# A two-layer hybrid attention and mixture-of-experts block on one core: the experts' rows go to a DRAM table and are fetched per token

## Chip, core and metric

One core of a Trainium2 chip (trn2). The metric is the device time of the program in microseconds. Kernels are compared with one another on the same chip, and "span" is the time from the first to the last instruction of one profiled execution.

## The reference, cut to what matters

256 tokens of width 1024 go through two layers. Layer 0 mixes with an mLSTM and a block attention, layer 1 with a compressed, a selected and a window attention; after each mixer comes the same routed feed-forward network, which is where the change lies:

```python
def hier_moe(x, w_g, b_g, w_e, b_e, w1, w3, w2):
    ...
    w_top = jax.nn.softmax(top_v, axis=-1) * g_w
    eid = g_top[:, None] * MOE_EXPERTS_PER_GROUP + top_i      # 2 of 16 experts for each token
    combine = jnp.einsum('tk,tke->te', w_top, jax.nn.one_hot(eid, MOE_EXPERTS, dtype=jnp.float32))
    out = jnp.zeros((T, D), jnp.float32)
    for e in range(MOE_EXPERTS):
        hdn = jax.nn.silu(xt @ w1[e]) * (xt @ w3[e])          # 1024 -> 256
        out = out + combine[:, e:e + 1] * (hdn @ w2[e]).astype(jnp.float32)
```

Everything is float32. The weights of one layer's experts are 3 x 16 matrices of 1.05 MB (50.3 MB); all of them are read once.

## The kernel before, in words

**Weights.** SyncE issues every load (L447) into a ring of 12 slots of one matrix each, in the order of use: 14 column blocks of the input projection, 4 row blocks of the output projection, 48 expert matrices, then the same for layer 1 with 8 compression matrices among them. Load n waits until the product that last used slot n mod 12 is done (`wait_used`, L449); for expert weights that is `hid_filled` (the four up matrices of a pair) or `y_filled` (its two down matrices).

**Router.** After the output projection (L1482, adds into h at L1126) the row norms are taken: squares on ScalarE (L691), the power on GpSimd (L605, L606), the scaling shared by VectorE and ScalarE (L969, L711), transposes on TensorE (L400). Then router products, and some 30 small operations on VectorE (L1142 to L1222) that end in `posm`, each token's place among its expert's rows (up to CAP = 64 rows per expert; more go through extra rounds behind an `If`, which is not taken here), and `comb`, its weights.

**The loop over 8 pairs of experts** (`moe`, L1611; `steps`, L1717). Rows 0 to 63 of every product are expert 2p, rows 64 to 127 expert 2p + 1.
- `gather` (L1653) brings the tokens' vectors to 128 columns with one-hot products: 8 blocks x 3 bf16 parts of the float32 vectors x 2 token tiles = 48 products of 128 columns into banks 0 and 1. The one-hot `pick` is built on VectorE (L1222), and `gathered` (L1237) copies the result with the norm's gain.
- `hidden` (L1664): 16 products of 512 columns (w1 and w3 side by side) into bank 2, two at a time on the halves of the array. SiLU on ScalarE (L861), the gating multiply on VectorE (L1250).
- `turn` (L1676): two transposes of the hidden rows and two of the token weights `wpick` (L1230), copied by ScalarE (L867).
- `down` (L1684): 8 products of 512 columns into banks 0 and 1.
- The result goes back to the tokens by products with a one-hot matrix, too. To keep float32 exactness with bf16 products, y times the slot weight is split into three bf16 parts: by ScalarE (L874), VectorE (L1246, L1296) and GpSimd (L660). `scatter` (L1696): 12 products of 512 columns that add into banks 4 to 7, which hold the sum over all experts and were seeded with h (`seed`, L1616). The last pair's four are in float32 (L1759).

The order on TensorE for pair p is: hidden(p), gather(p+1), turn(p), scatter(p-1), down(p). The loop is written with `Fori` for the middle pairs. After it, the next norm reads the banks directly (`squares_of_sums`, L694), or at the end of the kernel the final norm does (L1408), and four stores of 256 KB leave (L579).

A float32 product shows as two records in the trace.

## Time and profile before

| | us |
|---|---|
| median of 3 runs (lowest, highest) | 622.19 (620.61, 622.55) |
| the profiled execution's own time | 621.81 |
| its span | 620.0 |
| TensorE busy | 587.6 (95%) |
| VectorE, ScalarE, GpSimd busy | 233.5, 134.6, 76.3 |
| first gather to last scatter product, layer 0 | 168.42 to 305.40 |
| the same, layer 1 | 475.52 to 612.2 |

How to read it: the granted clock of TensorE is 0.977 on average over the span, and lower only around the norms and the routers. The core moved 147.73 MB, on average 238 GB/s; the DMA is busy in the two expert stages and in the first 60 us, and little in between. The profiled execution's time is 1.8 us above its span; both lie within the three runs.

### The profile page before, as it was taken

Reading aid. Unit: us, or ns where it says so; the run is one execution under the profiler, and the core shown is the slowest. Engines: PE = TensorE matmul, PEld = TensorE weight load, DVE = VectorE, ACT = ScalarE, POOL = GpSimd, SP = SyncE. Lnnn points to the kernel's source line nnn. Section 1 sums busy time; section 2 is a strip of 40 time slices with the busy share of each in tenths; the row PEclk is TensorE's granted clock in tenths of the full one; section 3 lists DMA queues with packets and bytes.
Section 4 is the critical chain, followed back from the end, with each engine's and each line's share of the span. In section 5 each row is a group of like instructions: output and inputs, shape, how many; then the busy total and the mean of one; then the engine's idle time right before and its main releaser. Section 6 shows DMA issues by size and latency. Waiting matters only on the chain.

```text
span 620.0 us, 8588 instructions
## 1 busy us (share of the span) xinstructions
PE 587.6 (95%) x3329; PEld 372.5 (60%) x3343; DVE 233.5 (38%) x585; ACT 134.6 (22%) x296; POOL 76.3 (12%) x98
## 2 busy tenths in 40 slices
PE   5999999999799999999799999999996999999994
PEld 4788888854454444444387888888444444444431
DVE  2341152302735544444222133363027255555432
ACT  3352322310401111111311112474013101111111
POOL 2000132200001111111001121243000011111110
PEclk9999999999799999999999997999998999999998
DMA  9997934233129999999966942310243499999801
GB/s 288 350 338 181 370 136 173 102 128 137 67 112 377 399 392 374 380 377 349 348 215 206 385 160 75 127 68 2 78 179 150 196 383 404 370 385 366 336 0 70
DMA packets 62925, 147.73 MB, mean 238 GB/s; under 512 B 9804, under 2 KB 43308, under 8 KB 54572
## 3 DMA queue, kind: packets, MB, share of 16 engines
q1 hardware_dynamic: 62892, 147.28, 65.6%
q8 instruction: 22, 0.36, 0.2%
q14 instruction: 11, 0.09, 0.0%
HBM read 146.22 MB, written 1.05 MB: 238 GB/s over the span
## 4 chain that ended last, share of the span: by engine, by line
PE 90%; DVE 3%; ACT 3%; issue 1%; DMA 1%; POOL 1%; DVEq 0%; POOLq 0%; SPq 0%; ACTq 0%
PE psum L396 79%; PE psum L1701 6%; PE psum L400 4%; ACT hs L691 1%; PE psum L1759 1%; ACT xT L723 1%; DMA const<-in_const_dram 1%; DVE arena L1222 0%; DVE arena L1246 0%; POOL rstd L606 0%; ACT arena L874 0%; ACT hs L711 0%; DVE h L1408 0%; DVE arena L1230 0%; DVE h L1126 0%
## 5 line engine op out<-in xcount | busy, mean ns | idle before, releaser
L396 PE MATMUL psum<-ring,arena 128*64 128x512 f32 (+2 forms) x1024 | 231.3, 567 | 1.4 <-ACT arena L867 1.4
L396 PEld LDWEIGHTS psum<-ring,arena 128*64 128x64 f32 (+2 forms) x1024 | 81.8, 140 | 140.2 <-issue 135.6
L396 PE MATMUL psum<-xT,ring 128*128 128x256 f32 x512 | 114.9, 385 | 0.0
L396 PEld LDWEIGHTS psum<-xT,ring 128*128 128x128 f32 x512 | 98.0, 193 | 15.3 <-issue 1.9
L396 PE MATMUL psum<-arena 128*128 128x128 bf16 (+5 forms) x756 | 94.3, 262 | 0.0
L396 PEld LDWEIGHTS psum<-arena 128*128 128x128 bf16 (+2 forms) x756 | 80.9, 164 | 4.0 <-issue 0.7
L660 POOL TENSOR_TENSOR arena<-arena 128x1024 bf16<-128x1024 f32 x14 | 29.9, 2139 | 243.2 <-DVE arena L1296 243.2
L396 PE MATMUL psum<-ring,xT 128*128 128x256 f32 x256 | 56.7, 380 | 0.0
L396 PEld LDWEIGHTS psum<-ring,xT 128*128 128x128 f32 x256 | 48.3, 190 | 6.8 <-issue 0.3
L728 ACT ACTIVATE arena<-psum 128x256 f32<-128x256 f32 (+5 forms) x52 | 24.0, 481 | 125.0 <-PE psum L396 124.5
L1246 DVE SCALAR_TENSOR_TENSOR arena<-psum,arena 128x1024 f32<-128x1024 f32 x14 | 18.0, 1283 | 82.7 <-ACT arena L874 82.7
L396 PE MATMUL psum<-arena,hs 128*128 128x128 bf16 x256 | 39.3, 237 | 2.8 <-DVE count_f L1253 2.6
L1230 DVE TENSOR_SCALAR arena<-const,arena 128x64 f32<-128x64 f32 x64 | 41.3, 707 | 0.3
L1701 PE MATMUL psum<-arena 128*128 128x512 bf16 x154 | 35.8, 379 | 0.9 <-issue 0.3
L396 PEld LDWEIGHTS psum<-arena,hs 128*128 128x128 bf16 x256 | 27.7, 151 | 14.5 <-DVE arena L1222 10.2
L1002 DVE TENSOR_TENSOR hs<-arena,const 64x512 f32<-64x512 f32 x20 | 19.6, 978 | 39.3 <-ACT arena L728 39.1
L1237 DVE TENSOR_TENSOR arena<-psum,norm_gain 128x512 f32<-128x512 f32 x32 | 22.1, 692 | 26.7 <-PE psum L396 26.7
L874 ACT ACTIVATE arena<-psum,arena 128x1024 bf16<-128x1024 f32 x14 | 15.6, 1114 | 74.8 <-PE psum L396 74.8
L617 POOL TENSOR_TENSOR hs<-arena,const 128x512 f32<-128x512 f32 x10 | 13.4, 1343 | 137.6 <-ACT arena L728 137.6
L861 ACT ACTIVATE arena<-psum 128x256 f32<-128x256 f32 x16 | 6.2, 387 | 103.0 <-PE psum L396 103.0
L1701 PEld LDWEIGHTS psum<-arena 128*128 128x128 bf16 x168 | 16.2, 98 | 17.9 <-issue 1.6
L1126 DVE TENSOR_TENSOR h<-psum,h 128x512 f32<-128x512 f32 x8 | 5.5, 692 | 56.9 <-PE psum L396 56.9
(168 smaller groups left out, 378.2 us busy)
## 6 DMA issues: line engine op xcount, KB each, us to landing
ring<-in_moe_w_dram SPq DMA_DIRECT2D x96, 1024.0 KB, 8.4
ring<-in_w_in_dram SPq DMA_DIRECT2D x24, 1024.0 KB, 11.1
ring<-in_w_out_dram SPq DMA_DIRECT2D x8, 1024.0 KB, 12.7
ring<-in_nsa_cmp_k_dram SPq DMA_DIRECT2D x4, 1024.0 KB, 10.4
ring<-in_nsa_cmp_v_dram SPq DMA_DIRECT2D x4, 1024.0 KB, 11.9
const<-in_const_dram SPq DMA_DIRECT2D x1, 1030.0 KB, 9.1
h<-in_x_dram SPq DMA_DIRECT2D x2, 512.0 KB, 3.8
out_dram<-h SPq DMA_DIRECT2D x4, 256.0 KB, 2.1
```

The lines of the kernel that those rows point to most:

```text
L396: return nc.tensor.matmul(o, lhsT, rhs, start=first, stop=last)
L400: return nc.tensor.transpose(o, i, ident[0:n, 0:n])
L617: nc.gpsimd.tensor_tensor(cosd[i % 2].rearrange("p (a b) -> p a b", a=2), raw, c, ALU.mult)\
L660: nc.gpsimd.tensor_tensor(y_part[2], y_rest, y_part[1], ALU.subtract).then_inc(y3_ready, 1)
L691: nc.scalar.activation(hs[:, tile, :], src, ACT.Square, scale=D ** -0.5, accum_out=ssq[:, n, tile:tile + 1]).then_inc(sq_done, 1)
L728: emptied(nc.scalar.activation(dst, b if src is None else src(b), ACT.Copy), name)
L874: nc.scalar.activation(y_part[0], bank_ap(0, 2), ACT.Copy, scale=slot_w[b]).then_inc(y1_ready, 1)
L1002: ins = V.tensor_tensor(sn[dst].rearrange("p (a b) -> p a b", a=2), raw[src], s, ALU.mult)
L1230: ins = V.tensor_scalar(wpick[b][:, t, i * CAP:(i + 1) * CAP], C("iota"), posm[:, t, ds(e, 1)], comb[:, t, ds(e, 1)], ALU.is_equal, ALU.mult)
L1237: return V.tensor_tensor(xg[b][:, k, :], bank_ap(half).rearrange("p (k s) -> p k s", k=KD // 2), g, ALU.mult)
L1246: return V.scalar_tensor_tensor(out=y_rest, in0=bank_ap(0, 2), scalar=slot_w[b], in1=y_part[0], op0=ALU.mult, op1=ALU.subtract)
L1701: ins = nc.tensor.matmul(bank_ap(4 + i), slot_hot[b][:, t:t + P], part[:, (i % 2) * BANK:(i % 2 + 1) * BANK], start=False, stop=True, skip ...
```

## The change

- **Scatter.** Pairs 0 to 6: ScalarE copies y (unweighted) to `y_sb` and stores the 128 rows to a DRAM table (`y_dram`), issued on ScalarE's own queue. When all seven are stored, GpSimd issues four indirect DMAs (two choices x two token tiles), each of which fetches one row of 4 KB for each of 128 tokens by the row numbers in `slot_row`; a token whose expert is in pair 7 fetches a row of zeros. VectorE computes the row numbers after the routing and adds the fetched rows, weighted, to h. Pair 7 is scattered by four float32 products, and four adds bring these banks to h. The seeds and the splitting in three parts go; `wpick` is built and turned for pair 7 alone. The next norm reads h, tile by tile.
- **Gather.** One gather for two pairs: 48 products of 256 columns into banks 4 to 7, `pick` for both built by one operation.
- **Weights.** The up weights of an expert are two slots, each with half of w1 and half of w3 (two DMAs of 512 KB), so the first half's slot is free after half of `hidden`. Five more slots are used in the expert stage only: four in memory that attention no longer needs once the output projection is done, one in `xT` after the router's product. The loads' order is as TensorE uses them. Layer 1's first load waits until the four row gathers have landed.
- **Order of pairs.** TensorE: first half of hidden(p+1), turn(p), second half of hidden(p+1), (gather), down(p). Hidden alternates between banks 2 and 3. The last pair's hidden comes after down(6). The loops are written out.

The diff, cut to its core:

```diff
-        pick = [view(TT * S2 // 2).bitcast(bf16).rearrange("p (t s) -> p t s", t=TT) for _ in range(2)]
+        pick = view(TT * SG // 2).bitcast(bf16).rearrange("p (t s) -> p t s", t=TT)
...
+        spare = [arena[:, 0:SLOT], arena[:, SLOT:2 * SLOT], arena[:, ARENA - 2 * SLOT:ARENA - SLOT],
+                 arena[:, ARENA - SLOT:ARENA], xT.rearrange("p k t -> p (k t)")]
+        slot_ap = [ring[:, i, :] for i in range(NSLOT)] + spare
...
+        y_dram = [nc.dram_tensor(f"y_rows{i}", (ZERO_ROW + 1, D), f32, kind="Internal").ap() for i in range(2)]
...
+            w13(0)
+            for p in range(1, PAIRS - 1):
+                w13(p)
+                w2(p - 1)
+            w2(PAIRS - 2)
+            w13(PAIRS - 1)
+            w2(PAIRS - 1)
...
+            for i in range(2 * TT):
+                sp.wait_ge(y_gathered[i], 16)
             for i in range(N_BEFORE_CMP):
                 load_z(1, i)
...
+            def collect(layer):
+                pool.wait_ge(rows_ready, layer + 1)
...
+                pool.wait_ge(y_stored, 16 * Y_PAIRS * (layer + 1))
+                for t in range(TT):
+                    for c in range(2):
+                        i = c * TT + t
+                        nc.gpsimd.indirect_dma_start(
+                            place(("y", layer, c))[:, t * D:(t + 1) * D], None, y_dram[layer][:, :],
+                            bass.IndirectOffsetOnAxis(ap=slot_row[:, i:i + 1], axis=0)).then_inc(y_gathered[i], 16)
...
+                def down_done(p, half):
+                    act.wait_ge(y_filled, 2 * (b0 + p) + half + 1)
+                    if half == 0 and Y_PAIRS * layer + p:
+                        act.wait_ge(y_stored, 16 * (Y_PAIRS * layer + p))
+                    nc.scalar.activation(y_sb[:, half * BANK:(half + 1) * BANK], bank_ap(half), ACT.Copy)\
+                        .then_inc(y_copied, 1)
+                def store(p):
+                    act.wait_ge(y_copied, 2 * (b0 + p) + 2)
+                    nc.scalar.dma_start(y_dram[layer][p * S2:(p + 1) * S2, :], y_sb).then_inc(y_stored, 16)
+                hidden_done(0)
+                for p in range(PAIRS - 2):
+                    turn_done(p)
+                    hidden_done(p + 1)
+                    down_done(p, 0)
...
+                    down_done(p, 1)
+                    store(p)
...
+                for t in range(TT):
+                    for c, w in enumerate((w1, w2)):
+                        vec.wait_ge(y_gathered[c * TT + t], 16 * (layer + 1))
...
+                        V.scalar_tensor_tensor(out=h[:, t, :], in0=place(("y", layer, c))[:, t * D:(t + 1) * D],
+                                               scalar=w[:, t:t + 1], in1=h[:, t, :], op0=ALU.mult, op1=ALU.add)\
+                            .then_inc(y_added, 1)
...
+                for k, i in enumerate((0, 2, 1, 3)):
+                    vec.wait_ge(scattered, 4 * layer + k + 1)
...
+                    V.tensor_tensor(piece, bank_ap(4 + i), piece, ALU.add).then_inc(h_updated, 1)
...
+                gather(0)
+                hidden_half(0, 0)
+                hidden_half(0, 1)
+                for p in range(PAIRS - 2):
+                    hidden_half(p + 1, 0)
+                    turn_hidden(p)
+                    hidden_half(p + 1, 1)
+                    if p % GROUP_PAIRS == 0 and p + GROUP_PAIRS < PAIRS:
+                        gather(p // GROUP_PAIRS + 1)
+                    down_half(p, 0)
+                    if p == PAIRS - 3:
+                        turn_hidden(p + 1)
+                    down_half(p, 1)
+                p = PAIRS - 2
+                down_half(p, 0)
+                down_half(p, 1)
+                hidden_half(p + 1, 0)
+                hidden_half(p + 1, 1)
+                turn_hidden(p + 1)
+                down_half(p + 1, 0)
+                down_half(p + 1, 1)
```

## Rows read from the trace of the kernel before

**Rows 1.** The chain that ended last, by engine.
```profile
PE 90%; DVE 3%; ACT 3%; issue 1%; DMA 1%; POOL 1%; DVEq 0%; POOLq 0%; SPq 0%; ACTq 0%
```

**Rows 2.** Windows: stretch in us, length, busy time by engine; last the granted clock, DMA share, GB/s.
```profile
core 0: us, PE busy (x) PEld busy (x) DVE busy (x) ACT busy (x) POOL busy (x), PEclk, DMA share, GB/s
168.40:305.40 137.00, 135.67 (x885) 65.13 (x892) 59.85 (x124) 17.46 (x26) 14.94 (x7) 0.99 0.91 340
475.50:612.50 137.00, 135.47 (x885) 65.09 (x892) 59.82 (x124) 17.78 (x28) 15.01 (x7) 0.99 0.70 276
154.00:168.00 14.00, 9.89 (x49) 5.13 (x47) 10.72 (x38) 6.17 (x15) 0.74 (x2) 0.78 0.22 75
202.00:213.00 11.00, 11.00 (x68) 4.43 (x65) 5.76 (x11) 1.50 (x2) 2.14 (x1) 1.00 1.01 416
192.00:197.00 5.00, 4.95 (x46) 2.75 (x43) 3.63 (x10) 0.39 (x1) 1.55 (x1) 1.00 1.02 409
185.00:285.00 100.00, 99.54 (x668) 47.42 (x672) 46.94 (x91) 12.59 (x18) 12.81 (x6) 1.00 0.99 382
285.00:315.00 30.00, 25.99 (x116) 12.67 (x114) 9.87 (x15) 8.24 (x14) 3.22 (x5) 0.94 1.10 348
```

**Rows 3.** Timeline of TensorE over one pair: start, duration in us, what, records.
```profile
217.76 10.52 PE L396 MATMUL psum<-ring,arena 128*64 128x512 f32 x48
...
231.37 0.60 PE L400 MATMUL psum<-const,arena 128*128 128x128 f32 x4
232.03 2.54 PE L1701 MATMUL psum<-arena 128*128 128x512 bf16 x11
234.50 10.52 PE L396 MATMUL psum<-ring,arena 128*64 128x512 f32 x48
```

**Rows 4.** Timeline at layer 0's routing and first gather.
```profile
163.10 3.76 PE L396 MATMUL psum<-h,const 128*128 128x512 f32 x4
...
168.42 0.41 PE L396 MATMUL psum<-arena,hs 128*128 128x128 bf16 x2 [1.28 <-DVE count_f L1253]
...
173.01 7.09 PE L396 MATMUL psum<-ring,arena 128*64 128x512 f32 x32
```

**Rows 5.** Timeline: the last scatter, the next norm's transposes, first projection, compression.
```profile
301.70 3.70 PE L1759 MATMUL psum<-arena 128*128 128x512 f32 x8
...
309.25 3.27 PE L400 MATMUL psum<-const,hs 128*128 128x128 f32 x16 [3.85 <-ACT hs L711]
...
312.37 5.99 PE L396 MATMUL psum<-xT,ring 128*128 128x256 f32 x27
...
333.18 7.11 PE L396 MATMUL psum<-ring,arena 128*32 128x256 f32 x128
```

**Rows 6.** Timeline: from the last hidden products to the flips.
```profile
295.10 0.39 ACT L861 ACTIVATE arena<-psum 128x256 f32<-128x256 f32 x1 [5.75 <-PE psum L396]
...
295.52 0.43 DVE L1250 TENSOR_TENSOR arena<-psum,arena 128x256 f32<-128x256 f32 x1 [1.35 <-ACT arena L861]
```

**Rows 7.** DMA issues: count, KB each, us from issue to landing.
```profile
ring<-in_moe_w_dram SPq DMA_DIRECT2D x96, 1024.0 KB, 8.4
...
out_dram<-h SPq DMA_DIRECT2D x4, 256.0 KB, 2.1
```

**Rows 8.** Costliest groups: busy us, mean ns of one, idle time before.
```profile
L660 POOL TENSOR_TENSOR arena<-arena 128x1024 bf16<-128x1024 f32 x14 | 29.9, 2139 | 243.2 <-DVE arena L1296 243.2
...
L1246 DVE SCALAR_TENSOR_TENSOR arena<-psum,arena 128x1024 f32<-128x1024 f32 x14 | 18.0, 1283 | 82.7 <-ACT arena L874 82.7
```

**Rows 9.** Timeline: the norm between output projection and router.
```profile
153.90 0.69 DVE L1126 TENSOR_TENSOR h<-psum,h 128x512 f32<-128x512 f32 x1 [1.02 <-PE psum L396]
...
154.63 1.06 ACT L691 ACTIVATE hs<-h 128x1024 f32<-128x1024 f32 x1 [2.28 <-DVE h L1126]
...
157.45 1.16 PE L400 MATMUL psum<-const,hs 128*128 128x128 f32 x8 [0.78 <-ACT hs L711]
```

**Rows 10.** Timeline of the kernel's end.
```profile
613.92 0.70 POOL L606 TENSOR_TENSOR rstd<-rstd,const 128x2 f32<-128x2 f32 x1
614.74 2.73 DVE L1408 SCALAR_TENSOR_TENSOR h<-psum,rstd,final_gain 128x512 f32<-128x512 f32 x4 [5.43 <-POOL rstd L606]
615.52 2.31 SPq L579 DMA_DIRECT2D out_dram<-h  x4
```

More of the change, by code:

```diff
@@ L291, in hybrid_kernel @@
[L291 to L303 removed]
+        loads, free_slots, last_load, slot_total = {}, list(range(NSLOT)), {}, [0] * len(slot_ap)
@@ L306, in hybrid_kernel, with place @@
+        def place(name):
+            return slot_ap[loads[name]["slot"]]
         jobs = Jobs(bank_filled, bank_emptied)
@@ new lines, in load_out, with w13_parts @@
+                    wait_used(sp, name)
+                    load(name, place(name).rearrange("p (a b) -> p a b", a=2), w[:, j])
+            def w13_parts(layer, e, half, dst):
+                for m in range(2):
+                    w = A[f"moe_w{1 + 2 * m}_{layer}"].rearrange("e (p k) n -> p e (k n)", k=KD)
+                    at = half * (SLOT // 2)
+                    yield (dst[:, m * (SLOT // 2):(m + 1) * (SLOT // 2)].unsqueeze(1),
+                           w[:, ds(e, 1), at:at + SLOT // 2])
@@ new lines, in gather, with hidden @@
+                        if k % 2:
+                            ins.then_inc(xg_filled, 1)
+                def hidden(bank, half, at, weights):
+                    for k in range(half * HALF, (half + 1) * HALF):
+                        if at is None:
+                            cols = 0
+                        else:
+                            cols = at % GROUP_PAIRS * S2
+                            if cols == 0 and k % 2 == 0:
+                                pe.wait_ge(xg_ready, 4 * (g0 + at // GROUP_PAIRS) + k // 2 + 1)
@@ new lines, in hidden, with hidden_half @@
+                            ins = mm(bank_ap(bank)[rows, :].rearrange("p (m n) -> p m n", m=2),
+                                     xg[:, k, cols + i * CAP:cols + (i + 1) * CAP], w[:, :, k % HALF, :],
+                                     k == 0, k == KD - 1)
+                    return ins
+                def hidden_half(p, half):
+                    if half == 0 and p >= 2:
+                        pe.wait_ge(turned_ready, b0 + p - 1)
+                    names = [("w13", layer, p, half, i) for i in range(2)]
+                    for name in names:
+                        wait_slot(name)
+                    hidden(2 + p % 2, half, p, [place(name) for name in names])\
+                        .then_inc(hid_filled if half else hid_half, 1)
@@ new lines, in down @@
+                def down(b, half, weights):
+                    for c in range(2):
+                        for i in range(2):
+                            rows = slice(i * CAP, (i + 1) * CAP)
+                            w = weights[i].rearrange("p (a b) -> p a b", a=2)
+                            ins = mm(bank_ap(half)[rows, :], turned[b][:, c * P + i * CAP:c * P + (i + 1) * CAP],
+                                     w[:, c, half * BANK:(half + 1) * BANK], c == 0, c == 1)
+                    return ins
@@ L1767, in moe @@
                 with pe.If(nx > 0):
+                    more = [slot_ap[s] for s in MORE_SLOTS[layer]]
                     mm(bank_ap(2)[:, 0:EXPERTS], counters[:, 1, :], sel[:, 0, :]).then_inc(more_pe[layer], 1)
```

664 lines of the change are left out of this document (312 added, 352 removed).

## The prediction, made before the result was known

> **What bounds the kernel now.** I read the chain of waits first. It is TensorE for 90% of the span [rows 1]. Then I read the two expert stages as windows: in both, TensorE is busy 135.5 of 137.0 us, at a granted clock of 0.99, and no row in them shows it waiting for a load [rows 2]. So the stage costs what TensorE's instructions cost. The second thing to see there is that the DMA is busy all the time too: share 0.99 over the 100 us from 185 to 285, at 382 GB/s. A change that shortens TensorE's work can run into this, so both have to be costed.
>
> One pair of experts repeats every 16.7 us [rows 3]: hidden and down products 10.52 us (24 products, 0.438 each), the gather 3.1 to 3.2 us (48 products, up to 231.37), four flips 0.6, twelve scatter products 2.54 (212 ns each). The rest of the stage is the first gather, 4.5 us because it starts at a low clock [rows 4], and the last four scatter products, 3.7 [rows 5]. Sum of before: 4.5 + 8 x 10.52 + 7 x 3.2 + 8 x 0.6 + 7 x 2.54 + 3.7 = 137.4 us. Measured: 168.42 to 305.40, 137.0. The terms are therefore whole, and I change them one by one.
>
> **Part by part, for one layer.** *Scatter.* The 7 x 12 products go: -17.8. The last pair's four stay.
>
> *Gather.* Four gathers of 256 columns instead of eight of 128. A scatter product shows 512 columns of bf16 at 212 ns [rows 3], so 256 columns take 106 ns and 48 of them 5.1 us (bounds: 3.2, if the weight load were the whole cost, and 6.4, if nothing were saved). Three at 5.1 plus a first one at low clock: the first of before took 4.5 for 3.2, having run 3.4 us at about half clock; 3.4 us at half clock do 1.7 us of work, so the new one takes 5.1 + 1.7 = 6.8. Together 22.1 instead of 26.9: -4.8.
>
> *Flips.* Two per pair, two more once: 18 instead of 32 at 0.15: -2.1.
>
> *Hidden and down.* Same products, same columns: 0. Splitting the weights changes only addresses.
>
> *Skewed order.* After hidden(p), TensorE does the first half of hidden(p+1), 3.5 us (8 products), before it flips pair p. What must happen meanwhile is SiLU 0.39 and the gating multiply 0.43, about 1.1 us with hand-overs [rows 6]: covered. Only the last pair has no cover. There the way from the end of hidden to down is 0.1 + 0.39 + 0.43 + 0.15 + 0.3 + 0.1 + 0.39 + 0.15 = 2.0 us; before, two scatters lay in it. +2.0.
>
> *Seeds.* The four products that put h into PSUM (3.76 us for two of them [rows 4]) go. They ran while VectorE normalised and routed, so 0; the clock was low there even with them. Bounds: -0.5 to +1 for the clock.
>
> *Routing on VectorE.* The first pick becomes one operation of about 0.6 us instead of four (0.74), same. The row numbers (8 small operations at 0.15 to 0.2) and one weight pick come after the first gathered copies and are needed 10 us later: 0. In the loop VectorE loses the weight picks, slot weights, the 1.28 us difference and the cast: no cost.
>
> *New sum:* 6.8 + 3 x 5.1 + 84.2 + 18 x 0.15 + 2.0 + 3.7 = 114.7 us, 22.4 less. Gather at 168.4, scatter ends at 283.1.
>
> **Do the loads keep up?** Per layer 48 loads of 1.05 MB. Before, 12 are in at the start; the DMA is nearly idle from 154 to 168 (share 0.22 [rows 2]). Five more slots are freed by the end of the output projection and by the router product, so 17 are in before 178.7, when the first half of hidden(0) frees slots. The first data then flows about 2 us later, 181. Thirty-one loads remain (32.5 MB), and seven stores of 0.52 MB. The rate when the queue isn't empty is 416 GB/s, and in the stretch that carried the 4 KB rows of the down weights 409 [rows 2]; new loads have 4 KB rows throughout, so I take 405, 2.59 us a load, 1.3 a store. By the slots' table no load is released too late to keep the queue filled from 181 on. Load 46 (last half of hidden(7)) lands at 181 + 29 x 2.59 + 5 x 1.3 = 263, the last down weight at 269. TensorE by its own terms wants them at 270.3 and 275.9 (down(6) ends at 266.8). So it doesn't wait, with 7 us to spare. At 382 GB/s the first would be 267.7: still no wait.
>
> **Waits that are new.** ScalarE copies y, then issues the store; behind it in its queue stand the next pair's turned copy and SiLU. Four issues take 2.31 us on SyncE's queue [rows 10], 0.6 each: covered by 3.5 us of hidden. The copy of pair p waits for store p-1. After the shortest block (10.8 us) there are some 14 us before TensorE would feel this, and loads land in 8.4 us median from issue [rows 7]: 0. POOL has nothing behind its gathers but the next norm.
>
> *The way of y at the end.* Store 6 leaves at 268.0 and lands near 271 (256 KB took 2.1 us [rows 7]). Then POOL issues four row gathers of 0.52 MB. No row shows one. Lower bound 1.3 us each, the data alone; upper by the nearest POOL row, 2.1 us [rows 8]; I take 1.3, since an issue does no arithmetic on the data. By 271 + 5.2 + 2.1 all are in at 278.3, the last weighted add (1.28 us, like the row of that shape [rows 8]) at 279.6. The first scatter product is out at 280.6, so this is hidden by 1 us; with 2.1 it is late by 2 us. The Trainium skill, "DMA: Bandwidth & Descriptors", section on the anatomy of one DMA on the gpsimd path, fits such a DMA as 2.0 us plus its bytes at 436 GB/s; this would be an estimated 3.2 us each, or pipelined the same 1.3 pitch.
>
> *Hand-over to layer 1.* Four PSUM adds of 0.7 follow the scatter products; the last ends at 284.5 (I allow 0.6 for VectorE's branch). From an add's start to the flips took 3.55 us at norm 1 [rows 9], 0.5 more here since both squares follow closely, then 1.4 to the first projection: 289.3. Before: 312.37 [rows 5]. -23.1. SyncE now holds layer 1's loads until the four gathers have landed, 278. Eleven loads are needed for the compression at 289.3 + 20.8 + 6 = 316 (three projections took 20.8 [rows 5]); at the 348 GB/s of such loads [rows 2] they are in at 278 + 2 + 33 = 313. 0, with 3 us left.
>
> *End of the kernel.* From gather to end took 620.0 - 475.5 = 144.5. New: 116.1 to the last add, 0.5 + 1.2 square, 1.1 power, 1.4 two products, 2.5 store [rows 10] = 122.8. -21.7.
>
> **Sum:** -23.1 - 21.7 = -44.8. The profiled execution took 621.81 us for a span of 620.0; the median of the three runs is 622.19, 0.38 more. Forecast 622.19 - 44.8 = 577.4, given as 577.5.
>
> **Rivals.**
> A. *The DMA becomes the bound.* Against it speak 416 and 409; for it the 348 of the stretch with 1 KB rows, and that stores and loads never ran together here. At 348 a load takes 3.01 and a store 1.51: load 46 lands at 276, the last at 282, TensorE wants them at 270.3 and 275.9: 6 to 7 us per layer, 590; with slow stores on top, 594. The Trainium skill, the same page, Specifications, states a limit of about 358 GB/s per core for HBM; the trace's 100 us at 382 don't agree. By that figure the estimate is about 587.
> B. *Stores stand behind the loads.* If a store waited for all loads issued before it (seven in backlog by the table, 18 us), ScalarE's wait for it would pass the 14 us and the loop would fall to the DMA's pace, 6 x 2.59 + 1.3 = 16.8 us a pair: nothing gained but the prefetch, 600 to 618. The landing times of before (8.4 us) speak against it for one queue; two queues it doesn't show.
> C. *POOL's gathers are slow: slower than before.* The place is the end of each layer; nothing hides them but 9 us of the last pair. They decide from 1.6 us a gather, and eat the whole gain of 22.4 at 1.6 + 22.4 / 4 = 7.2 us each. At 8 us: about 625 to 630. For it: 128 addresses each, written by a program. Against: POOL does 1024 elements on 128 lanes in 2.1.
> D. *It changes nothing:* no mechanism but B at its worst.
>
> **Chances.** Forecast (571 to 583) 0.53. A (583 to 594) 0.27; here belong also moderate lateness of y, 2 to 4 us a gather, which gives the same times. B 0.08, C 0.06, between these (594 to 600, a bit of each) 0.06. Range 571 to 594, 0.80. About 0.3% (1.9 us) is what can be told from no change. Faster 0.93, within 0.3% 0.01, slower 0.06.
>
> **What would show it.** Right: scatter products (12 per pair) gone; gather products near 106 ns; in the stage TensorE busy over 95% and its length near 115 us; last weights landed before hidden(7) begins; the last PSUM add starts as soon as its scatter ends. Wrong at A: TensorE idle in the second half of the stage, released by loads, DMA share 1.0. Wrong at B: ScalarE's y copy released by the store. Wrong at C: VectorE's weighted adds released by the row gathers after the scatter is done. Wrong in the sum: 256-column products well over 106 ns, or a gap before each flip.

## The result, and the profile after

The changed kernel takes 594.06 us, median of 4 runs (593.56 to 596.17), against 621.53 us for the kernel before on the same chip. The ratio is 0.9564 [0.9535, 0.9594]: 27 us gained where 44.8 were forecast. The profiled execution took 596.17 us, 2.1 more than the median, for a span of 594.3, so in spans the gap is 594.3 - 575.2 = 19.1 us (620.0 - 44.8 = 575.2).

I read it in the same order as before. First the chain that ended last, by engine and by line, which answers to [rows 1]:

```profile
PE 78%; DMA 9%; SPq 5%; DVE 3%; ACT 2%; POOL 1%; issue 1%; POOLq 0%; DVEq 0%; ACTq 0%
PE psum L443 75%; SPq L519 5%; DMA ring<-in_w_in_dram 3%; DMA y_rows<-arena 3%; PE psum L447 3%; DMA ring<-y_rows,slot_row 2%; POOL ring L729 1%; ACT xT L782 1%; ACT hs L759 1%; ACT arena L936 1%; DVE h L1484 0%; DVE h L1416 0%; SPq L491 0%; DVE h L1201 0%; DVE arena L1299 0%
```

TensorE held 90% of the chain before and holds 78% now. The new members are a store (y_rows<-arena), the row gathers (ring<-y_rows,slot_row), POOL's issue of them (L729), and SyncE's issues of layer 1's loads (L519). The windows say where (columns as in [rows 2]):

```profile
154.00:168.00 14.00, 5.38 (x43) 3.65 (x41) 10.15 (x34) 5.46 (x14) 0.74 (x2) 0.82 0.86 296
169.08:285.50 116.42, 115.00 (x602) 52.07 (x602) 22.59 (x53) 16.26 (x34) 3.94 (x4) 0.98 0.88 341
462.09:578.80 116.71, 115.27 (x602) 52.17 (x602) 22.98 (x53) 16.25 (x34) 3.92 (x4) 0.98 0.87 338
190.00:270.00 80.00, 80.00 (x440) 36.55 (x438) 12.06 (x20) 12.04 (x25) 0.00 (x0) 1.00 1.02 408
270.00:275.00 5.00, 5.00 (x26) 1.68 (x24) 0.00 (x0) 1.09 (x2) 0.00 (x0) 1.00 0.23 95
285.00:290.00 5.00, 0.50 (x2) 0.00 (x0) 4.09 (x5) 0.00 (x0) 0.00 (x0) 0.92 0.36 114
290.00:295.00 5.00, 0.78 (x4) 0.78 (x5) 2.73 (x6) 2.31 (x5) 2.12 (x6) 0.50 1.07 353
```

The stage itself (gather start to scatter end) went from 137.0 to 116.4 us, with TensorE busy for 115.0 of them. The forecast had 114.7, so only 1.7 us of the loss lie there. From 190 to 270 us TensorE is busy without a break while the DMA carries 408 GB/s, so the loads kept up. The larger part is from 285 on, where TensorE is idle for most of 10 us and comes back at a granted clock of 0.50, the lower of its two levels (1.2 GHz).

The timeline over that end, all engines, in the order of time. This is the view to learn from, since each line names in brackets how long its engine was idle and what ended it:

```profile
266.73 0.33 ACTq L941 DMA_DIRECT2D y_rows<-arena  x1
...
273.30 1.09 ACT L936 ACTIVATE arena<-psum 128x512 f32<-128x512 f32 x2 [6.60 <-DMA y_rows<-arena]
...
274.42 0.33 ACTq L941 DMA_DIRECT2D y_rows<-arena  x1
...
277.88 1.11 POOL L729 DMA_INDIRECT ring<-y_rows,slot_row  x1 [120.47 <-DMA y_rows<-arena]
278.21 3.65 PE L443 MATMUL psum<-arena 128*64 128x512 f32 x16 [0.47 <-ACT arena L929]
...
279.29 0.95 POOL L729 DMA_INDIRECT ring<-y_rows,slot_row  x1 [0.30 <-issue]
...
281.80 3.70 PE L1820 MATMUL psum<-arena 128*128 128x512 f32 x8
...
282.35 1.28 DVE L1380 SCALAR_TENSOR_TENSOR h<-ring,arena,h 128x1024 f32<-128x1024 f32 x1 [5.11 <-DMA ring<-y_rows,slot_row]
...
284.66 2.52 DVE L1380 SCALAR_TENSOR_TENSOR h<-ring,arena,h 128x1024 f32<-128x1024 f32 x2 [1.02 <-DMA ring<-y_rows,slot_row]
287.98 1.28 DVE L1380 SCALAR_TENSOR_TENSOR h<-ring,arena,h 128x1024 f32<-128x1024 f32 x1 [0.80 <-DMA ring<-y_rows,slot_row]
288.13 2.72 SPq L519 DMA_DIRECT2D ring<-in_w_in_dram  x3
289.37 2.48 DVE L1416 TENSOR_TENSOR h<-psum,h 128x512 f32<-128x512 f32 x4
...
294.22 3.68 PE L447 MATMUL psum<-const,hs 128*128 128x128 f32 x16 [8.72 <-DVE hs L1048]
...
297.69 2.62 PE L443 MATMUL psum<-xT,ring 128*128 128x256 f32 x7
...
328.05 7.17 PE L443 MATMUL psum<-xT,ring 128*128 128x256 f32 x32 [0.34 <-DMA ring<-in_w_in_dram]
```

Store 5 leaves at 266.73. ScalarE's next copy, of pair 6 into the same buffer, waits for it: idle 6.60 us, released by the DMA. So store 6 leaves at 274.42, not at 268.0. It lands, POOL issues four gathers 1.2 to 1.4 us apart, and VectorE's weighted adds wait for them three times; the last starts at 287.98. TensorE's last product ends at 285.50, but the PSUM adds (L1416) start only at 289.37. They are four in one group, back to back: nothing but VectorE paces them. SyncE's loads for layer 1 are released by the same gathers, at 288.13. The first projection starts at 297.69; [rows 5] have 312.37. The last line is the first projection behind the compression: TensorE waits 0.34 us there for a load that was held. From 288.13 to 328.05 the chain that ended last runs through these loads and their issues, which are the SPq L519 share above and more than half of the in_w_in one, and not through the norm.

That the copy of pair 6 is the exception shows in the waits of the whole kernel (us in total, times, longest): ScalarE's copies wait for a store twice, once in each layer, and never earlier in a loop.

```profile
ACT arena L936 <- DMA y_rows<-arena: 13.1, 2, 6.6
```

Of the DMA issues (answering to [rows 7]), one group of loads and the stores; the last number is the median from issue to landing in us:

```profile
ring<-in_moe_w_dram SPq DMA_DIRECT2D x104, 512.0 KB, 11.4
...
y_rows<-arena ACTq DMA_DIRECT2D x14, 512.0 KB, 6.7
```

The gathers' issue on POOL, among the costliest groups, 982 ns of busy time each:

```profile
L729 POOL DMA_INDIRECT ring<-y_rows,slot_row x8 | 7.9, 982 | 243.8 <-DMA y_rows<-arena 242.0
```

The kernel's end has the same pattern in layer 1 (it answers to [rows 10]):

```profile
574.92 0.94 POOL L729 DMA_INDIRECT ring<-y_rows,slot_row  x1 [0.30 <-issue]
...
582.32 1.28 DVE L1380 SCALAR_TENSOR_TENSOR h<-ring,arena,h 128x1024 f32<-128x1024 f32 x1 [2.21 <-DMA ring<-y_rows,slot_row]
583.71 2.49 DVE L1416 TENSOR_TENSOR h<-psum,h 128x512 f32<-128x512 f32 x4
```

Where the 19.1 us are: layer 0's first projection starts 8.4 us later than forecast (297.69 against 289.3), the stretch from there to layer 1's gather is 1.2 longer than before (164.4 against 163.2), and from that gather to the end it takes 132.2 instead of 122.8, 9.4 more. Of these 9.4, 8.0 are the last PSUM add, which ends at 586.20 (462.09 + 124.1, forecast 116.1); the other 1.4 are behind it.

**Theory:** the way of y, from pair 6's copy to the last weighted add, is the new end of each layer, and it is late for a chain of reasons: the one y buffer, then a store's and the gathers' own latency. **Rival 1:** the traffic of stores and gathers slows the loop or the loads. **Rival 2:** the low clock after idle stretches is the larger part. The runs below tell these apart.

### The profile page after: what moved, and what is told of

Read it like the earlier page. It is cut to its first block, busy times and chain, and to the rows that moved or that the text cites. A ratio compares the mean times of both kernels' runs of the same rounds, so it can differ in the third digit from the quotient of the medians.

```text
span 594.3 us, 6955 instructions
## 1 busy us (share of the span) xinstructions
PE 540.6 (91%) x2747; PEld 344.8 (58%) x2747; DVE 168.4 (28%) x446; ACT 132.8 (22%) x313; POOL 56.5 (10%) x96
## 4 chain that ended last, share of the span: by engine, by line
PE 78%; DMA 9%; SPq 5%; DVE 3%; ACT 2%; POOL 1%; issue 1%; POOLq 0%; DVEq 0%; ACTq 0%
PE psum L443 75%; SPq L519 5%; DMA ring<-in_w_in_dram 3%; DMA y_rows<-arena 3%; PE psum L447 3%; DMA ring<-y_rows,slot_row 2%; POOL ring L729 1%; ACT xT L782 1%; ACT hs L759 1%; ACT arena L936 1%; DVE h L1484 0%; DVE h L1416 0%; SPq L491 0%; DVE h L1201 0%; DVE arena L1299 0%
## 5 line engine op out<-in xcount | busy, mean ns | idle before, releaser
L443 PE MATMUL psum<-ring,arena 128*64 128x512 f32 (+2 forms) x832 | 197.1, 562 | 0.0
L443 PEld LDWEIGHTS psum<-ring,arena 128*64 128x64 f32 (+2 forms) x832 | 70.3, 141 | 108.6 <-issue 106.0
L443 PE MATMUL psum<-arena 128*128 128x256 bf16 (+6 forms) x660 | 127.1, 375 | 0.9 <-ACT arena L929 0.9
L443 PEld LDWEIGHTS psum<-arena 128*128 128x128 bf16 (+3 forms) x660 | 80.8, 161 | 26.0 <-issue 19.9
L936 ACT ACTIVATE arena<-psum 128x512 f32<-128x512 f32 x32 | 18.9, 598 | 82.7 <-PE psum L443 69.6
L447 PE MATMUL psum<-const,hs 128*128 128x128 f32 x64 | 12.8, 372 | 20.9 <-DVE hs L1048 18.9
L729 POOL DMA_INDIRECT ring<-y_rows,slot_row x8 | 7.9, 982 | 243.8 <-DMA y_rows<-arena 242.0
L443 PE MATMUL psum<-arena,hs 128*128 128x256 bf16 x128 | 26.8, 293 | 2.5 <-DVE count_f L1336 2.5
L447 PEld LDWEIGHTS psum<-const,hs 128*128 128x128 f32 x64 | 11.0, 212 | 23.7 <-DVE hs L1048 14.1
L447 PEld LDWEIGHTS psum<-const,arena 128*128 128x128 f32 (+2 forms) x124 | 13.1, 135 | 18.0 <-issue 11.7
L707 POOL TENSOR_SCALAR arena<-arena 128x128 f32<-128x128 f32 (+1 forms) x40 | 19.0, 488 | 32.4 <-DVE arena L1103 32.3
## 6 DMA issues: line engine op xcount, KB each, us to landing
ring<-in_moe_w_dram SPq DMA_DIRECT2D x104, 512.0 KB, 11.4
arena<-in_moe_w_dram SPq DMA_DIRECT2D x20, 512.0 KB, 12.4
```

Of the source, the lines that this page charges most:

```text
L443: return nc.tensor.matmul(o, lhsT, rhs, start=first, stop=last)
L447: return nc.tensor.transpose(o, i, ident[0:n, 0:n])
L707: ins = nc.gpsimd.tensor_scalar(p[:, a:b], p[:, a:b], arec[:, u % NPROB, t:t + 1], 1.0 if gate is None else gate[t], ALU.mult, ALU.mult)
L729: nc.gpsimd.indirect_dma_start(place(("y", layer, c))[:, t * D:(t + 1) * D], None, y_dram[layer][:, :], bass.IndirectOffsetOnAxis(ap=slot_ ...
L936: nc.scalar.activation(y_sb[:, half * BANK:(half + 1) * BANK], bank_ap(half), ACT.Copy)\
```

## The experiments

All are edits of the changed kernel, each compared with the kernel before on the same chip (621.99, 620.84 and 621.15 us for the three groups of runs: the first four, the next four, the last three). Costs of a version are differences of medians; the profiled execution of the changed kernel took 2.1 us more than its median, so differences of spans come out that much larger. The three groups ran on three chips, so where two runs of different groups are compared, the difference of their ratios is given too.

**1. A second place for pair 6's y.** Pair 6 copies into a free part of the second slot that the gathers fill last, so its copy does not wait for store 5.

```diff
-                    if half == 0 and Y_PAIRS * layer + p:
+                    if half == 0 and Y_PAIRS * layer + p and p != Y_PAIRS - 1:
                         act.wait_ge(y_stored, 16 * (Y_PAIRS * layer + p))
-                    nc.scalar.activation(y_sb[:, half * BANK:(half + 1) * BANK], bank_ap(half), ACT.Copy)\
+                    nc.scalar.activation(y_of(p)[:, half * BANK:(half + 1) * BANK], bank_ap(half), ACT.Copy)\
```

> Edit: pair 6's y is copied to and stored from memory of its own, so that its copy no longer waits for store 5. Theory 1 (the single y buffer is what is late: down(6) follows down(5) after 3.5 us, while store 5 takes 6.5 us to land): ScalarE copies at 266.1 instead of 273.3, store 6 leaves at 267.3 instead of 274.4, lands under load at about 272, the fourth gather lands near 283.5 instead of 288, and each layer is 4 to 6 us shorter: 583 to 586 us. Rival (the four row gathers are the bound, and store 6 under load lands as late as before): the gathers begin within 2 us of 277.9 and the time stays above 590.

Measured: 590.81 us, ratio 0.9481 [0.9456, 0.9506]. Its timeline:

```profile
267.41 0.60 ACT L939 ACTIVATE ring<-psum 128x512 f32<-128x512 f32 x1 [1.12 <-PE psum L443]
...
269.75 0.33 ACTq L944 DMA_DIRECT2D y_rows<-ring  x1
...
275.26 1.11 POOL L729 DMA_INDIRECT ring<-y_rows,slot_row  x1 [118.22 <-DMA y_rows<-ring]
...
286.35 2.48 DVE L1419 TENSOR_TENSOR h<-psum,h 128x512 f32<-128x512 f32 x4
...
325.20 7.17 PE L443 MATMUL psum<-xT,ring 128*128 128x256 f32 x32 [0.80 <-DMA ring<-in_w_in_dram]
```

The wait is gone and store 6 leaves 4.7 us earlier (4.3 of them the wait; this stage began 0.35 earlier). The theory had it at 267.3, since it took 266.1, the copy of pair 5's second half, for that of pair 6, which here begins at 267.41. The store goes out among loads and right behind store 5, and needs 5.5 us to the first gather instead of 3.5. Of the 4.7 us only 2.6 reach the gathers. The first projection starts 3.0 us earlier (294.68), but TensorE then waits 0.80 us instead of 0.34 for a held load, later runs at a granted clock of 0.77 (354.4 to 369.5) where the changed kernel has 0.89 (355 to 371), and layer 1's gather starts only 1.3 us earlier (460.78). By the medians the one buffer costs 3.3 us in all, by the ratios 5.2, and not the 8 to 11 of my theory: right in kind, too large in size. The rival's time (above 590) came true, its landing (within 2 us of 277.9) didn't.

**2. No table.** The stores, the row gathers and the weighted adds are left out, so the kernel computes no share of the table's experts; TensorE's work and the loads stay. Layer 1's loads are released when down 6 is done, so this run lacks the hold, too.

```diff
                 def store(p):
-                    act.wait_ge(y_copied, 2 * (b0 + p) + 2)
-                    nc.scalar.dma_start(y_dram[layer][p * S2:(p + 1) * S2, :], y_sb).then_inc(y_stored, 16)
+                    return
...
-            collect(0)
...
-                        V.scalar_tensor_tensor(out=h[:, t, :], in0=place(("y", layer, c))[:, t * D:(t + 1) * D],
-                                               scalar=w[:, t:t + 1], in1=h[:, t, :], op0=ALU.mult, op1=ALU.add)\
-                            .then_inc(y_added, 1)
+                        V.memset(pick[:, t, 2 * c:2 * c + 2], 0.0).then_inc(y_added, 1)
```

> Edit: the DRAM table's whole way is left out (no stores, no row gathers, no weighted adds), so the experts of pairs 0 to 6 don't reach the output; everything else stays, and layer 1's loads are released when down(6) is done. If the way of y is all that the sum missed besides 2 us of small terms, the PSUM adds end 1 us after the scatter in both layers (286.3 instead of 291.85 in layer 0), and the time is 578 to 582 us. Rival (stores and gathers also slow the weights' loads or TensorE inside the loop): below 576, with a shorter loop. Rival (something else at the hand-over): 585 or more.

Measured: 581.33 us, ratio 0.935 [0.9329, 0.937], as expected. In its timeline the adds follow the scatter products one by one:

```profile
282.46 0.69 DVE L1408 TENSOR_TENSOR h<-psum,h 128x512 f32<-128x512 f32 x1 [5.68 <-PE psum L1812]
...
291.03 9.16 PE L443 MATMUL psum<-xT,ring 128*128 128x256 f32 x39
```

The whole way of y, with the later release of the loads that hangs on it, costs 594.06 - 581.33 = 12.7 us of 16.6 missing (594.06 - 577.5). The stage is as long as in the changed kernel: stores beside loads do not slow TensorE.

**3. The loads for layer 1 are not held.**

```diff
-            for i in range(2 * TT):
-                sp.wait_ge(y_gathered[i], 16)
             for i in range(N_BEFORE_CMP):
                 load_z(1, i)
```

> Edit: layer 1's loads no longer wait for the row gathers. Theory (the hold keeps the DMA free for the store and the gathers, and costs 0.3 us of waiting at the fourth projection): the loads start near 270, store 6 and the four gathers of layer 0 share the DMA with them and land 3 to 6 us later, layer 1's gathers don't change: 596 to 600 us. Rival (the hold itself delays the first projections): 588 to 592 us.

Measured: 601.21 us, ratio 0.9662 [0.964, 0.9684], slower than the changed kernel by 7 and just above the 596 to 600 of the theory. Its timeline:

```profile
274.91 0.33 ACTq L939 DMA_DIRECT2D y_rows<-arena  x1
...
282.52 1.11 POOL L727 DMA_INDIRECT ring<-y_rows,slot_row  x1 [124.73 <-DMA y_rows<-arena]
...
290.77 1.28 DVE L1378 SCALAR_TENSOR_TENSOR h<-ring,arena,h 128x1024 f32<-128x1024 f32 x1 [13.12 <-DMA ring<-y_rows,slot_row]
```

Beside a backlog of loads store 6 takes 7.6 us to POOL (3.5 with the hold) and the first gather 8.3 us to VectorE (4.5). The hold pays: it leaves the DMA to the store and the gathers.

**4. Twelve slots instead of 17.**

```diff
-        SPARE = list(range(NSLOT, len(slot_ap)))
+        SPARE = []
```

> Edit: the five spare slots are not used, 12 slots as before. Theory (with 17 slots the loads just keep up, and the DMA is the next bound): 36 loads remain when hidden(0) starts instead of 31; at 412 GB/s they and the stores end near 282, TensorE wants the last weights at 277, so TensorE waits for loads in the second half of the stage, 4 to 8 us a layer, and the time is 600 to 612 us. Rival (the spare slots do nothing, since the DMA is faster than the need): within 2 us of 594.

Measured: 609.71 us, ratio 0.9785 [0.9757, 0.9813], within the theory's 600 to 612. Its waits, of TensorE for the expert weights, in us in total, times, longest:

```profile
PE psum L443 <- DMA ring<-in_moe_w_dram: 13.4, 8, 3.0
```

The changed kernel has no such line. This is what rival A of the prediction looks like, made by hand: with 12 slots the DMA is idle before the stage again (share 0.22 from 154 to 168 us, against 0.86 above), and 15.6 us are lost. The five more slots are what lets the loads keep up.

**5. A row of zeros for each partition.** Tokens that have no row of their own all read one row of zeros; here each partition has its own.

```diff
-        y_dram = [nc.dram_tensor(f"y_rows{i}", (ZERO_ROW + 1, D), f32, kind="Internal").ap() for i in range(2)]
+        y_dram = [nc.dram_tensor(f"y_rows{i}", (ZERO_ROW + P, D), f32, kind="Internal").ap() for i in range(2)]
...
-                V.tensor_scalar(slot_row[:, :], slot_f.rearrange("p c t -> p (c t)"), float(ZERO_ROW), None, ALU.min)\
+                V.tensor_scalar(slot_row[:, :], slot_f.rearrange("p c t -> p (c t)"), C("zero_row"), None, ALU.min)\
```

> Edit: instead of one row of zeros that every token with an expert in pair 7 fetches, 128 rows of zeros, one for each partition. Theory (many fetches of one row are what makes a gather take 1.9 us after the first instead of 1.3): the gathers land 1.3 us apart and the last one near 285.5 instead of 288, 2 us less in each layer: 589 to 591 us. Rival (the rows of one gather are slow wherever they lie): 593 to 595 us and the same landings.

Measured: 594.56 us, ratio 0.9561 [0.9535, 0.9586]: no change, a miss. The first gather to the last weighted add's end takes 10.8 us instead of 11.4 in layer 0 and 10.6 instead of 12.6 in layer 1, where runs 1, 3, 4, 6 and 11, with one row of zeros, have 11.0 to 11.4; and layer 0's expert gather starts 1.0 us later (170.13). The shared row may cost some tenths of a microsecond a layer. It is not the 2 us of the theory.

**6. TensorE kept busy at the norm and the routing.** Products of constants into an unused bank.

```diff
+                def keep_busy(n, cols=BANK):
+                    for _ in range(n):
+                        mm(bank_ap(4)[:, 0:cols], ident, const[:, 0:cols])
...
+                keep_busy(2)
+                norm(1 + 2 * layer, lambda: keep_busy(1))
+                keep_busy(2)
...
                 fill(ins, ("logits", layer))
+                keep_busy(4)
```

> Edit: TensorE does ten float32 products of 512 columns that nobody reads between the output projection and the first gather, where it was idle (the seeds of before did four). Theory (the idle stretch lowers the granted clock, and the first gather pays 7.4 us instead of 5.5): the first gather takes 5.5 to 6.0 us, the router's path doesn't grow, 1 to 2 us less a layer: 590 to 593 us. Rival (the seeds' removal cost nothing and the clock falls all the same): no change, or slower by the products that delay the router's.

Measured: 590.94 us (executions from 586.92 to 592.65), ratio 0.9494 [0.9449, 0.9539], in the theory's range; the interval just touches that of the changed kernel. The granted clock from 154 to 168 us is 1.00 instead of 0.82. TensorE's timeline of this kernel, the first gather's begin, the hidden products behind it, and two products that wait for held loads:

```profile
167.88 0.41 PE L443 MATMUL psum<-arena,hs 128*128 128x256 bf16 x2 [0.28 <-DVE arena L1299]
...
173.31 4.08 PE L443 MATMUL psum<-ring,arena 128*64 128x512 f32 x18
...
322.46 1.07 PE L443 MATMUL psum<-ring,arena 128*32 128x256 f32 x16 [0.49 <-DMA ring<-in_nsa_cmp_v_dram]
...
325.48 8.86 PE L443 MATMUL psum<-xT,ring 128*128 128x256 f32 x32 [0.82 <-DMA ring<-in_w_in_dram]
```

In the changed kernel the same rows are at 169.08 and 176.47: the gather takes 5.43 us at full clock and 7.39 after the low one. Layer 0 is 3.2 us ahead there (1.2 of them by an earlier start), but keeps only 0.7 of them to layer 1's gather (461.41 against 462.09). The two waits above are one part. Another is the clock behind them: the 32 products at 325.48 run at a granted clock of 0.81 and take 8.86 us, where those at 328.05 in the changed kernel take 7.17 at 1.00. A third is not explained by loads: 32 products of the same shape at 362.14 take 9.29 us against 7.94. They follow 32 products of 15 columns, behind which the clock falls in the kernel before, too (0.76 from 372 to 386); why it falls further in one execution than in another stays open.

**7. h is finished in another order.** VectorE adds rows and PSUM by halves of h, so that the next norm starts on the first half.

```diff
-                for i in (0, 2, 1, 3):
+                for i in range(4):
                     pe.wait_ge(y_copied, 2 * (b0 + PAIRS - 1) + i % 2 + 1)
...
+                step(add_rows(0, 0))
+                step(add_rows(0, 1))
+                add_bank(0).then_inc(h_updated, 1)
+                add_bank(1).then_inc(h_updated, 1)
+                step(add_rows(1, 0))
+                step(add_bank(2))
+                add_bank(3).then_inc(h_updated, 1)
+                vec.wait_ge(h_updated, 8 * layer + 7)
+                add_rows(1, 1).then_inc(h_updated, 1)
```

> Edit: VectorE's eight adds at the end of a layer in another order: tile 0's fetched rows and banks first, tile 1's last fetched row as the very last. Theory (behind the last gather there stand 1.3 us of its own add and 2.5 us of bank adds, which need not wait for it): h is complete 1.5 to 2.5 us earlier in each layer, 590 to 592 us. Rival (VectorE is busy all the time behind the first gather, so the order doesn't matter): 593 to 595 us.

Measured: 596.19 us, ratio 0.9591 [0.9568, 0.9614]: no gain, a miss. The first projection does start 2.7 us earlier (294.96; 0.7 of them because the stage began at 168.38), and then its timeline shows:

```profile
322.59 1.07 PE L443 MATMUL psum<-ring,arena 128*32 128x256 f32 x16 [1.35 <-DMA ring<-in_nsa_cmp_v_dram]
325.56 1.92 PE L443 MATMUL psum<-ring,arena 128*32 128x256 f32 x16 [1.90 <-DMA ring<-in_nsa_cmp_v_dram]
...
329.13 8.79 PE L443 MATMUL psum<-xT,ring 128*128 128x256 f32 x32
```

The compression waits for weights whose loads were held: the hold ends with the last gather (the first load leaves at 288.70, 288.13 in the changed kernel), so it doesn't move with what VectorE does sooner. What is won ahead of the waits (3.25 us) is lost at them. More is lost behind them: TensorE comes back at a granted clock of 0.51 (325.56 to 329.10), and the next 32 products take 8.79 us instead of 7.17. Layer 1's gather starts at 465.42, later than without the edit.

**8. All of 1, 5, 6 and 7 together.**

> Edit: e1's own memory for pair 6's y, 128 zero rows, the products that keep TensorE busy, and the other order of adds, together. If each gains what it is expected to (3.3 measured for the first, 3 to 4, 2 to 4, 3 to 4) and they add up: 578 to 583 us. If the zero rows do nothing: 581 to 586. If the gains fall on one another: 585 to 588.

Measured: 584.96 us (executions from 580.89 to 586.33), ratio 0.9404 [0.9357, 0.945], between the second and the third of the three forecasts. The compression still waits for held loads (0.91 us, then 0.82 at the projection behind it).

**9. The same, and one load of layer 1 is let go as soon as store 6 has landed.**

```diff
+            sp.wait_ge(y_stored, 16 * Y_PAIRS)
+            load_z(1, 0)
             for i in range(2 * TT):
                 sp.wait_ge(y_gathered[i], 16)
-            for i in range(N_BEFORE_CMP):
+            for i in range(1, N_BEFORE_CMP):
```

> Edit, on e8: SyncE issues layer 1's first load as soon as store 6 has landed, the others after the row gathers as before. Theory (with a shorter tail the loads of layer 1, which start only after the gathers, are now waited for at the compression, 2 to 4 us; one load of 1 MB fits beside the gathers): TensorE's waits at the compression fall by about 3 us and the gathers land at most 1 us later, 582 to 584 us. Rival (what a load takes from the gathers is as much as it gains, as in e3): 585 to 587.

Measured: 581.71 us, ratio 0.9361 [0.9346, 0.9377], the fastest version that computes the whole result, 12.4 us under the changed kernel (12.6 by the ratios). Beside the load the first gather is added at 279.93, 7.0 us after its issue, and the first projection starts 1.2 us later than in run 8 (291.27). But no wait for a load stands in the compression or behind it, and layer 1's gather starts at 455.63 against run 8's 457.18. Its timeline:

```profile
267.26 0.33 ACTq L947 DMA_DIRECT2D y_rows<-ring  x1
272.13 12.94 SPq L519 DMA_DIRECT2D ring<-in_w_in_dram  x3
272.97 1.10 POOL L732 DMA_INDIRECT ring<-y_rows,slot_row  x1 [116.09 <-DMA y_rows<-ring]
...
292.45 7.79 PE L443 MATMUL psum<-xT,ring 128*128 128x256 f32 x35
```

**10. The gathers read another table.** All stores stay, but the gathers read rows of the expert weights, and so wait only for pair 6's products. In this kernel the rows of the experts of pairs 0 to 6 are replaced by other numbers.

```diff
-                pool.wait_ge(y_stored, 16 * Y_PAIRS * (layer + 1))
+                pool.wait_ge(y_filled, 2 * (PAIRS * layer + PAIRS - 1))
...
-                            place(("y", layer, c))[:, t * D:(t + 1) * D], None, y_dram[layer][:, :],
+                            place(("y", layer, c))[:, t * D:(t + 1) * D], None, y_other[:, :],
```

> Edit: the four row gathers read rows of the layer 0 down weights instead of the table, so the experts of pairs 0 to 6 are replaced by other numbers in the output, and need not wait for any store; they start when down(6) is done. Stores stay. Theory (the table's cost is its chain of latencies, store 5, store 6, gathers, and not the traffic): the gathers start at 269, are in by 280 to 281 and hidden behind the last pair, 581 to 584 us, as without the table. Rival (the traffic, or the gathers themselves, cost several us a layer even when started early): above 586.

Measured: 584.37 us, ratio 0.9411 [0.9395, 0.9426], at the upper end of what the theory had. Its timeline:

```profile
270.53 1.11 POOL L730 DMA_INDIRECT ring<-in_moe_w_dram,slot_row  x1 [113.02 <-PE psum L444]
...
282.08 1.28 DVE L1381 SCALAR_TENSOR_TENSOR h<-ring,arena,h 128x1024 f32<-128x1024 f32 x1 [0.93 <-DMA ring<-in_moe_w_dram,slot_row]
...
283.46 2.02 DVE L1417 TENSOR_TENSOR h<-psum,h 128x512 f32<-128x512 f32 x3
```

Same stores, same bytes, same four gathers, only 7.4 us earlier: the PSUM adds start at 283.46, 1.0 us behind those of run 2. The fourth gather is not fast here either. It is issued at 274.44, just ahead of store 6, and added at 282.08, 7.6 us later; it only begins early enough. Of the 12.7 us that the way of y costs, 9.7 are its place in the order, 3.0 the rest (by the ratios 9.5 and 3.8).

**11. The regular order to the end.** Down 6 comes after hidden 7, not ahead of it.

```diff
-                for p in range(PAIRS - 2):
+                for p in range(PAIRS - 1):
...
-                down_half(p, 0)
-                down_half(p, 1)
-                hidden_half(p + 1, 0)
-                hidden_half(p + 1, 1)
```

> Edit: the loop runs on to the last pair in its regular order, so hidden(7) lies between down(5) and down(6); the loads follow it. Theory (the end order brings down(6) 7 us forward, but with one y buffer store 5's landing gives this back): ScalarE's copy of y(6) no longer waits, store 6 leaves at about 275 as it did at 274.4, and the scatter ends 2 us earlier, since down(6) covers the last SiLU and gating; 592 to 596 us. Rival (the end order works as meant, store 6 leaves later by what down(6) is later): 600 us or more.

Measured: 601.87 us, ratio 0.9693 [0.9677, 0.9709], a miss: the theory had 592 to 596, and the rival's 600 or more came true. Its timeline:

```profile
277.35 0.33 ACTq L937 DMA_DIRECT2D y_rows<-arena  x1
280.80 1.11 POOL L725 DMA_INDIRECT ring<-y_rows,slot_row  x1 [123.09 <-DMA y_rows<-arena]
...
292.93 2.48 DVE L1407 TENSOR_TENSOR h<-psum,h 128x512 f32<-128x512 f32 x4
```

There is no wait for the buffer now (pair 6's copies are released by TensorE), and yet store 6 leaves 2.9 us later than in the changed kernel, and everything behind it is 2.9 to 3.6 us later per layer, 7.8 in all. The early down 6 is worth its wait: it puts the store at 274.4 with one buffer, 269.8 with two, 277.4 without the reordering. The wait for the buffer eats some 4 us of the lead that the order gives, and not all of it.

## Why the prediction was off

The direction and most of TensorE's sum were right; the time lies just above the range. What failed is the way of y at the end of each layer, which the prediction had "hidden by 1 us": without it the kernel takes 12.7 us less (run 2), of 16.6 missing. The first step wrong in it is that the copy of pair p has to wait for store p-1, put at nothing; the others are landing times. By its steps:

- **Scatter, flips, hidden and down:** gone or unchanged as forecast. The stage took 116.4 and 116.7 us against 114.7.
- **Gather:** 5.45 us for 48 products, 114 ns each where I had 106: 0.35 more for each of three. The first took 7.4 instead of 6.8. It ran 3.8 us at the low clock (169.08 to 172.9) where I had 3.4. Together 1.7 us per layer; in run 6 the first gather at full clock is 2.0 us shorter.
- **Loads keep up:** right. 408 GB/s over 80 us against the 405 assumed, and TensorE waits for no expert weight. The Trainium skill, "DMA: Bandwidth & Descriptors", Specifications, puts the HBM limit of a core at about 358 GB/s, as half of what two cores share. Here one core runs, and its trace is above that figure; the prediction used it without this condition. Rival A, whose times (583 to 594 in the chances) the result touches, is not what happened; run 4 shows how it would look. The prediction set "moderate lateness of y" beside A at the same times, and that did happen, though not by the 2 to 4 us a gather that it named: the pitch of the gathers is 1.3.
- **The copy of pair p waits for store p-1:** the step that failed. The prediction put it as "After the shortest block (10.8 us) there are some 14 us before TensorE would feel this", and costed it at 0. Two errors are in it. The shortest distance is not a block: at the end down 6 follows down 5 directly, and its copy is due at 267.8 (run 1's 267.41 and the 0.4 us by which that run is ahead), 1.1 us after store 5 was issued. And I asked only when TensorE would feel it. TensorE never does; the way of y does, and it was the next thing to end. Store 6 left at 274.42 instead of 268.0. Of these 6.4 us, 4.3 are the wait (run 1), and the other 2.1 were there without it, from TensorE's own lateness (0.7 before the gather, 169.08 instead of 168.4, and 1.7 in the gathers).
- **Landing times:** mis-sized. "Lands near 271", 3 us after leaving, came from a store with nothing beside it. It was 3.5 here (to the first gather's issue), 6.5 for store 5, which left among loads, 5.5 in run 1. The Trainium skill, the same page, Queues, rings and completion order, says that a DMA engine takes turns between queues and that a completion is signalled behind all earlier writes of that engine. That fits the 6.5 us and speaks, as the trace does, against rival B, where a store would have stood behind all loads.
- **Gathers:** the pitch was right (1.3 us on average), the latency behind it was not. From the first issue to the last landing I had 7.3 us; it is 10.1 (277.88 to 287.98), as a gather lands 4.5 us after its issue begins at the first and 6.2 at the fourth; in layer 1 it is 4.5 and 7.4. An issue is 0.94 to 1.11 us of POOL. By the fit that the prediction cites from the Trainium skill (3.2 us each, an estimate) the last would have landed at 285; the trace has it 3 later.
- **Sum of this part in layer 0:** 2.1 + 4.3 + 0.5 + 2.8 = 9.7 us for the last weighted add (289.26 instead of 279.6). One us of that was cover; the PSUM adds, no longer paced by products, win 1.3 back (end 291.85, 7.4 late); the norm at the low clock after 8.7 us of idle loses 1.0 more: 8.4.
- **End of the kernel:** from the scaling of the final norm to the end the prediction had 1.4 + 2.5 = 3.9 us. Its own [rows 10] give 5.3 (614.74 to 620.0), and the changed kernel takes 5.3, too (589.00 to 594.3). This is the 1.4 us behind the last PSUM add, an error of the sum and not of the kernel.
- **Layer-1 loads held, 0 cost with 3 us left:** the cost is small, since the compression moved nearly as far as the release did, but nothing is left of the 3 us. TensorE already waits 0.34 us at 328.05. So this is the next bound: runs 1, 6, 7 and 8 wait longer there, and run 9 won because it freed one load.
- **Low clock (rival 2 behind the profile):** a real but smaller part: the first projections took 21.8 us to the compression against 20.8 before. Run 6 gives 3.1 us for the whole kernel by the medians, but it keeps TensorE busy ahead of the gather only. What the low clock costs at the hand-over (the 1.0 in the norm and the 1.0 in the projections) is read from the trace and no run took it away.
- **Signs:** of what the prediction said would show it right, the scatter products are gone, a gather product takes 114 ns, and the stage is 116.4 us long with TensorE busy for 99%; but the PSUM adds don't start as the scatter ends. The sign of rival B (ScalarE's copy released by a store) and that of rival C (weighted adds released by the gathers after the scatter) both appear. Neither rival is what happened. In B the copies would wait all through the loop, and they wait once in each layer; in C the issues on POOL would be slow, and they take 1.1 us at most.

Runs 2, 10 and 1 together show the cause: latency in the order of stores and gathers, not their traffic. Left open is how a gather's 4.5 to 7.4 us split between POOL's issue, the DMA and the completion; run 5 only excludes that the shared row of zeros is the larger part.

## What to carry to other kernels

When a result is handed over through memory, follow the last piece of it, not a typical one: list for it the copy, the buffer it needs, the store, its landing, the gather's issue and landing, and take each landing time at the load that the DMA has at that moment. A wait that is covered for the engine you watch can be uncovered for another chain; ask of each new wait who else is behind it. And when a chain is shortened, look at once at what was timed by its end, here loads held for its sake. Three of the single improvements (runs 1, 6 and 7) lost part of their lead or all of it between there and layer 1's gather, by the waits and by the lower clock behind them, and the four together gained again when one load was let go.

## What the hardware showed that I had not expected

- A 512 KB store took 2.6 us from issue to landing when nothing else ran, 6.7 in the median and 7.1 at most over the 14, most of them beside loads at 400 to 425 GB/s.
- One core's DMA held 400 to 425 GB/s in 15 of the 16 5-us windows from 190 to 270 us (the other: 340), reads of 4 KB rows with 0.5 MB stores among them.
- A gather of 128 rows of 4 KB by computed row numbers costs POOL 0.94 to 1.11 us, follows the one before at 1.2 to 1.4 us, and lands 4.5 us after its issue begins at the first of four and 6.2 or 7.4 at the fourth; beside one load the first took 7.0 (run 9), with many in the queue 8.3 (run 3).
- A wait for the DMA can cost TensorE more than the wait: behind 1.35 and 1.90 us of it (run 7) the granted clock was 0.51 for 3.5 us and 0.81 for the next 8.8. Behind the single wait of 0.80 in run 1 it was 1.00.
- The DMA did not stop all at once: from 270 to 275 us, with the loads nearly done, its share was 0.23, and store 5 was reported as landed only at 273.3.
